# Low parts and products of the recurrence strips on VectorE, squares of a on ScalarE

**Trace summary.** One profiled execution on the slowest core, in us unless ns is written; L12 is line 12 of the kernel. 1 busy time (PEld: TensorE's weight loads), 2 busy tenths in 40 slices (PEclk: granted clock), 3 DMA queues, 4 the chain that ended last, 5 costly groups with the idle time before them and its releaser, 6 DMA issues.

```text
span 2783.6 us, 42154 instructions
## 1 busy us (share of the span) xinstructions
PE 2694.4 (97%) x15030; PEld 2346.1 (84%) x15030; DVE 1726.3 (62%) x1724; ACT 1364.2 (49%) x1540; POOL 516.3 (19%) x206
## 2 busy tenths in 40 slices
PE   8999899999999899999999997999999999999998
PEld 7787777888888688888888886878988888888887
DVE  6666787323224465666666667797666666666666
ACT  5566556444344344444444444466554454444444
POOL 4665565444444310000000001000000000000000
PEclk9999999999999999999999999999999999999999
DMA  6344444556555345555555552543455555555554
GB/s 245 136 174 169 167 166 151 197 189 204 178 191 186 124 159 196 181 189 190 184 194 192 182 182 91 195 140 128 157 182 185 185 181 191 193 194 189 187 183 159
DMA packets 132287, 491.81 MB, mean 177 GB/s; under 512 B 14688, under 2 KB 14688, under 8 KB 132192
## 3 DMA queue, kind: packets, MB, share of 16 engines
q1 hardware_dynamic: 132192, 490.52, 52.0%
HBM read 488.36 MB, written 2.10 MB: 176 GB/s over the span
## 4 chain that ended last, share of the span: by engine, by line
PE 85%; DVE 7%; issue 3%; ACT 3%; POOL 1%; DMA 1%; ACTq 0%; SPq 0%; DVEq 0%; POOLq 0%
PE ps_b L345 22%; PE ps_a L345 21%; PE ps_b L349 11%; PE ps_a L349 11%; PE ps_b L431 3%; PE ps_b L433 3%; PE ps_b L432 3%; PE ps_a L431 2%; PE ps_a L432 2%; PE ps_a L433 2%; DVE w_lo L1079 2%; PE ps_a L482 1%; PE ps_b L659 1%; DVE bconv L1481 1%; ACT w_hi L711 1%
## 5 line engine op out<-in xcount | busy, mean ns | idle before, releaser
L711 ACT ACTIVATE w_hi<-w_raw 128x1024 fp32r<-128x1024 f32 (+1 forms) x908 | 970.1, 1076 | 1207.9 <-PE ps_b L349 395.9
L1079 DVE TENSOR_TENSOR w_lo<-w_raw,w_hi 128x1024 fp32r<-128x1024 f32 (+1 forms) x758 | 962.6, 1288 | 725.1 <-ACT w_hi L711 717.6
L1675 POOL TENSOR_TENSOR w_lo<-w_raw,w_hi 128x1024 fp32r<-128x1024 f32 (+1 forms) x150 | 425.7, 2841 | 462.9 <-ACT w_hi L711 460.4
L345 PE MATMUL ps_b<-xx,w_hi 128*128 128x512 f32 x1184 | 306.0, 401 | 23.9 <-DVE xx L1103 9.5
L345 PE MATMUL ps_a<-xx,w_hi 128*128 128x512 f32 x1120 | 286.3, 398 | 13.1 <-DVE xx L1103 9.3
L345 PEld LDWEIGHTS ps_b<-xx,w_hi 128*128 128x128 f32 x1184 | 219.0, 194 | 65.3 <-issue 20.2
L345 PEld LDWEIGHTS ps_a<-xx,w_hi 128*128 128x128 f32 x1120 | 204.4, 192 | 51.4 <-issue 9.7
L345 PE MATMUL ps_b<-ff,w_hi 128*128 128x512 f32 x864 | 216.3, 392 | 0.0
L345 PE MATMUL ps_a<-ff,w_hi 128*128 128x512 f32 x864 | 216.3, 392 | 0.0
L1732 POOL TENSOR_TENSOR squares<-squares 128x1024 f32<-128x1024 f32 x6 | 15.2, 2538 | 1042.8 <-ACT squares L879 1042.8
L349 PEld LDWEIGHTS ps_b<-xx,w_lo 128*128 128x128 f32 x1184 | 163.2, 193 | 30.4 <-DVE w_lo L1079 19.1
(11 more groups left out here) (276 smaller groups left out, 3879.5 us busy)
## 6 DMA issues: line engine op xcount, KB each, us to landing
w_raw<-w_dram SPq DMA_DIRECT2D x836, 512.0 KB, 4.0
w_raw<-w_dram SPq DMA_DIRECT2D x72, 640.0 KB, 4.3
zz<-x_dram SPq DMA_DIRECT2D x4, 512.0 KB, 6.6
out_dram<-res SPq DMA_DIRECT2D x4, 512.0 KB, 2.6
const<-const_dram SPq DMA_DIRECT2D x1, 449.0 KB, 10.4
prm<-prm_dram SPq DMA_DIRECT2D x1, 308.0 KB, 9.9
```

What stands on the lines that cost most here:

```text
L345: nc.tensor.matmul(group[:, j, :], w_hi[:, r, o * P:o * P + P], moving(src, at + k), start=k == 0, stop=False)
L711: act.activation(w_hi[:, r, 0:width], w_raw[:, r, 0:width], ACT.Copy).then_inc(hi_done, 1)
L1079: dve.tensor_tensor(w_lo[:, r, 0:width], w_raw[:, r, 0:width], w_hi[:, r, 0:width].bitcast(F32), ALU.subtract).then_inc(lo_even if r % 2 = ...
L1675: pool.tensor_tensor(w_lo[:, r, 0:width], w_raw[:, r, 0:width], w_hi[:, r, 0:width].bitcast(F32), ALU.subtract).then_inc(lo_odd, 1)
```

**Starting point.**

- Median of 3 runs: 2782.46 us (2780.19 to 2785.17)
- Profiled execution: 2785.43 us, its span 2783.6 us
- TensorE matmul busy over the span: 2694.4 us (97%)
- VectorE busy: 1726.3 us (62%)
- ScalarE busy: 1364.2 us (49%)
- GpSimd busy: 516.3 us (19%), nearly all in the first 35% of the span
- TensorE busy in 140 to 210 us (recurrence): 66.04 of 70 us
- TensorE busy in 560 to 630 us (merge strips): 70.00 of 70 us

**Task.**

```python
u = centred_dwconv(lru_x, lru_conv_w, lru_conv_b, LRU_CONV_LEFT)          # 4 taps
# for each direction (forward, backward):
r = sigmoid(einsum('bshd,hde->bshe', uh, w_a) + b_a)
i = sigmoid(einsum('bshd,hde->bshe', uh, w_x) + b_x)
log_a = -LRU_C * r * softplus(-lam)
a = exp(log_a)
gated_x = sqrt(-expm1(2.0 * log_a)) * (i * u)
h[t] = a[t] * h[t - 1] + gated_x[t]                                        # a scan over tokens
...
y_lru = einsum('bsw,wd->bsd', h_fwd + h_bwd, w_lru_out)
v = centred_dwconv(conv_cg * conv_x, sc_conv_w, sc_conv_b, SHORT_CONV_LEFT)
y_conv = einsum('bsc,cd->bsd', conv_bg * v, w_conv_out)
merged = sigmoid(g_lru) * y_lru + sigmoid(g_conv) * y_conv
```

**Patch.** GpSimd makes no low parts, products or squares any more. VectorE makes the low parts of all four slots; in a round they are placed one by one, with the other work of VectorE spread between them. The products of the input gate with u move to VectorE, the squares of a to ScalarE. Exp and tanh go direction by direction with a piece's high part between them, and the second strip of a round takes its PSUM banks one at a time, in the order in which ScalarE frees them.

```diff
@@ TensorE, strip
-                    for o, (k, j) in enumerate(tiles[first:first + main]):
+                    in_turn = list(enumerate(tiles[first:first + main]))
+                    if free_bank is not None and p == 0:
+                        in_turn.sort(key=lambda o: o[1][1])
+                    for o, (k, j) in in_turn:
                         if j == 0:
                             need(k)
-                        if k == 0 and j == SN - 1 and free_last is not None:
-                            free_last()
+                        if k == 0 and free_bank is not None:
+                            free_bank(j)
...
-                strip(q + 2, e + 1, other, xx, KT, nothing, free=lambda: pe.wait_ge(gate_out, 8 * s - 1),
-                      free_last=lambda: pe.wait_ge(gate_out, 8 * s))
+                strip(q + 2, e + 1, other, xx, KT, nothing, free_bank=lambda j: pe.wait_ge(gate_out, 8 * s - 3 + j))
@@ ScalarE, three
                 split(q + 3, 0)
-                of_r(aa, s, ACT.Exp).then_inc(a_ready, 1)
+                of_r(aa, s, ACT.Exp, 0)
                 split(q + 3, 1)
+                of_r(aa, s, ACT.Exp, 1).then_inc(a_ready, 1)
                 split(q + 3, 2)
-                of_r(tt, s, ACT.Tanh).then_inc(tanh_ready, 1)
+                of_r(tt, s, ACT.Tanh, 0)
                 split(q + 3, 3)
+                of_r(tt, s, ACT.Tanh, 1).then_inc(tanh_ready, 1)
                 split(q + 4, 0)
+                act.wait_ge(a_ready, s)
+                act.wait_ge(tanh_ready, s)
+                for way in range(2):
+                    last = act.activation(gates[:, :, way, 0, :], aa[:, way, :, :], ACT.Square)
+                last.then_inc(sq_ready, 1)
+                split(q + 4, 1)
                 if conv:
                     hi_of(uu[:, :, 0:S], uf[:, :, :], u_made, s + 1, u_hi)
-                splits(q + 4, N8, (1, 2, 3))
+                splits(q + 4, N8, (2, 3))
@@ VectorE
-            def los(q, width=N8, slots=(0, 2)):
+            def los(q, width=N8, slots=range(RING)):
@@ VectorE, three (the new order; before: low parts of even slots only)
+                def low(p):
+                    wide = p // 4 < 2 or p // 4 >= 6 and not last_heads
+                    lo(q + p // 4, p % 4, N10 if wide else N8)
+                def times_u(heads):
+                    for way in range(2):
+                        own.done(dve.tensor_tensor(gates[:, heads, way, 1, :], gates[:, heads, way, 1, :],
+                                                   uf[:, heads, :], ALU.mult))
...
+                for p in range(5, 9):
+                    low(p)
+                dve.wait_ge(gate_out, 8 * s - 4)
+                times_u(slice(0, 2))
+                low(9)
+                low(10)
+                low(11)
...
                     total(e, main, padded[:, :, 2:2 + S])
+                low(12)
+                dve.wait_ge(gate_out, 8 * s)
+                times_u(slice(2, 4))
+                low(13)
...
+                    conv_u(s, 0)
+                    conv_u(s, 1)
+                low(14)
...
+                low(18)
+                one_less(1).then_inc(one_minus, 1)
+                low(19)
...
                     total(e + 1, other, padded[:, :, 2:2 + S])
+                low(20)
+                low(21)
                 dve.wait_ge(root_ready, s)
+                own.need()
+                for way in range(2):
+                    own.done(dve.tensor_tensor(tt[:, way, :, :], tt[:, way, :, :], gates[:, :, way, 1, :], ALU.mult))
+                low(22)
+                own.need()
+                scans(0, slice(None))
+                low(23)
+                scans(1, slice(None, None, -1))
+                low(24)
...
                                   ALU.add).then_inc(h_sum, 1)
+                low(25)
+                low(26)
+                lo_of(hh[:, heads_now, S:2 * S], gates[:, :, 0, 0, :], hh[:, heads_now, 0:S], s, h_hi, h_lo)
+                low(27)
...
                     times(e + 2, main, padded[:, :, 2:2 + S], vg=False)
+                    low(28)
                     own.need()
                     conv_v(s - 1)
@@ GpSimd
-                los(q + 1, N10)
-                pool.wait_ge(gate_out, 8 * s - 4)
-                times_u(slice(0, 2))
-                los(q + 2)
-                pool.wait_ge(gate_out, 8 * s)
-                times_u(slice(2, 4))
-                los(q + 3)
...
-                    last = pool.tensor_tensor(gates[:, :, way, 0, :], aa[:, way, :, :], aa[:, way, :, :], ALU.mult)
-                last.then_inc(sq_ready, 1)
-                los(q + 4)
-                los(q + 5)
-                los(q + 6, wide)
```

More of the change, by code:

```diff
@@ L196, in build @@
         gate_out = sem("gate_out")
-        iu_ready, a_ready, sq_ready = sem("iu_ready"), sem("a_ready"), sem("sq_ready")
+        a_ready, sq_ready = sem("a_ready"), sem("sq_ready")
         tanh_ready, one_minus, root_ready = sem("tanh_ready"), sem("one_minus"), sem("root_ready")
@@ L327, in strip @@
             def strip(q, e, group, src, kt, need, per=8, gates_of=None, gates_in=None, nout=SN, free=None,
-                      free_last=None, r0=0, ks=None, at=0):
+                      free_bank=None, r0=0, ks=None, at=0):
                 tiles = [(k, j) for k in ks or range(kt) for j in range(nout)]
@@ L740, in _, with of_r @@
             halves(1, 16, GA)
-            def of_r(dst, s, function):
+            def of_r(dst, s, function, way):
                 for hd in range(SN):
[L745 to L748, removed]
+                    c = way * HT + hd - 4 + 4 * s
+                    last = act.activation(dst[:, way, hd, :], gates[:, hd, way, 0, :], function,
+                                          scale=decay[:, ds(c, 1)])
                 return last
@@ L798, in plain @@
                 halves(e, 4 * q + 8, group, nout)
-            for b in range(4):
-                v_hi(b)
             def gate(q, banks, which):
@@ L821, in merge_strips @@
                 gate(q + 2, GB[:, 0:2, :], 1)
-            splits(35)
+            for r in range(RING):
+                split(35, r)
+                v_hi(r)
             splits(36, N10)
-            act.wait_ge(iu_ready, 10)
             gate(34, GA[:, 0:2, :], 0)
@@ L1114, in _ @@
             for b in range(4):
-                if b % 2 == 0:
-                    lo(0, b)
+                lo(0, b)
                 lo_of(xx[:, 4 * b:4 * b + 4, S:2 * S], zz[:, 4 * b:4 * b + 4, :], xx[:, 4 * b:4 * b + 4, 0:S],
@@ L1152, in _, with conv_u @@
             dve.memset(sink[:, :, :, :], 0.0).then_inc(h_lo, 1)
-            los(2)
-            def conv_u(s):
-                taps = []
+            los(2, N8, (0, 1, 2))
+            u_taps = [None] * SN
+            def conv_u(s, k):
                 for hd in range(SN):
[L1159 to L1171, removed]
+                    y, x, w = uf[:, hd, :], padded[:, hd, k:k + S], column("lru_w", k * HT + hd + 4 * s)
+                    if k == 0:
+                        ins = dve.tensor_scalar(y, x, w, column("lru_b", hd + 4 * s), ALU.mult, ALU.add)
+                    else:
+                        own.need(u_taps[hd])
+                        ins = dve.scalar_tensor_tensor(y, x, w, y, ALU.mult, ALU.add)
+                    if k == 3 and hd == SN - 1:
+                        ins.then_inc(u_made, 1)
+                    else:
+                        u_taps[hd] = own.done(ins)
             def conv_v(b):
@@ L1198, in _ @@
             total(0, GB, padded[:, :, 2:2 + S])
-            conv_u(0)
-            lo(3, 0)
+            lo(2, 3)
+            for k in range(4):
+                conv_u(0, k)
+            los(3, N8, (0, 1))
             lo_of(uu[:, :, S:2 * S], uf[:, :, :], uu[:, :, 0:S], 1, u_hi, u_lo)
-            lo(3, 2)
+            los(3, N8, (2, 3))
             los(4, N10)
@@ L1209, in three, with scans, one_less @@
                 main, other = (GA, GB) if odd else (GB, GA)
-                lo(q + 1, 2, N10)
-                los(q + 2)
+                heads_now = ds(4 * s - 4, 4)
+                def low(p):
[5 more added lines that the diff above has]
+                                                   uf[:, heads, :], ALU.mult))
+                def scans(way, order):
+                    for hd in range(SN):
+                        own.done(dve.tensor_tensor_scan(gates[:, hd, way, 0, order], aa[:, way, hd, order],
+                                                        tt[:, way, hd, order], 0.0, ALU.mult, ALU.add))
+                def one_less(way):
+                    return dve.scalar_tensor_tensor(tt[:, way, :, :], gates[:, :, way, 0, :], 1.0, tt[:, way, :, :],
+                                                    ALU.add, ALU.mult)
+                for p in range(5, 9):
[5 more added lines that the diff above has]
+                low(11)
                 if last_heads:
@@ L1216, in three @@
                     total(e, main, padded[:, :, 2:2 + S])
-                lo(q + 3, 0)
```

(103 more changed lines are left out.)

**Forecast.** Rounds were taken as bound by TensorE being fed; about 8 us a round leave, the handover wait and clock come back, net 5 us, 25 us in five rounds: 2757 us, 8 in 10 between 2741 and 2773.

**After the run.** New time over old: 0.9863, so faster.

The changed kernel takes 2745.04 us (2741.89 to 2747.25, 4 runs) against 2782.97 us: 37.9 us less, ratio 0.9863 with a 95% interval of 0.9846 to 0.988. The predicted time was 2757 us, in a range of 2741 to 2773 us.

A forecast was written before the change was run, and what follows sets the result against it.

The forecast's parts named there:

- GpSimd's work held VectorE's up by about as much as it took off it: Recurrence rounds: VectorE gains 12 x 1.3 us of low parts and 2.5 us of products, loses about as much stretch; near 62 us.
- the 3.96 us wait: Recurrence round: TensorE's wait of 3.96 us for a low part that stood behind the scans leaves the path.
- its small sibling: Recurrence round: a like wait of 1.4 us for a low part leaves the path.
- the gates' wait: Recurrence round: most of the 1.25 us wait for the gates' bank leaves the path.
- the wait would come back at the handover: Before the strip is turned over: the first gate matmul's 1.19 us wait grows to about 3.5 us, plus about 1 us of clock.
- The count of the chain: Low 24 to 27, the sum and h's low part one after the other before the strip's turnover, 1.2 to 1.5 us each.
- the start would be even: Start of the kernel, where VectorE also has the decay series: about even.
- the merge strips would stay: Merge strips: TensorE is full already, so they stay as they are.
- ScalarE had room for the squares: Recurrence round: ScalarE takes two squares of about 1 us at 49.3 us busy, off the path.
- 1 to 2 us a round were lost to the clock: Recurrence round, kernel before: beside 7.7 us idle, 1 to 2 us go to matmuls at the lower clock after a gap.
- The side that was feared: Every round: VectorE falls behind at the scans, TensorE waits 9 us more than it saves over all, 2791 us; slower 0.05.

**Why the prediction was right, and which term was too large.**

The main cause. Each round of the recurrence has one chain of VectorE work (one minus, product, scans, sum, the low parts between them, the handover of the strip's PSUM banks), and TensorE waits for its links or its end. With GpSimd idle no VectorE instruction with two SBUF inputs has to stand behind one of GpSimd's any more, and the chain ends 27.8 us after the third strip begins, not 33.8 us. That took a round from 83.1 to 76.4 us, and with the rearranged order it took the kernel from 2782.97 to 2745.04 us. With GpSimd's work gone but VectorE's order kept coarse as before, the kernel took 2754.55 us: 29.6 us under the kernel before on that chip, of which the one-by-one banks are 3.4 us by the trace (five waits of 1.24 us that became 0.56). That leaves 26 us for taking GpSimd's work away (29.6 - 3.4) and about 9.5 us for laying the low parts out piece by piece, whose interval just touches that of the whole change. The banks' share was read, not run alone, and that exp and tanh now go direction by direction was not separated from the 26 us.

- **That GpSimd's work held VectorE's up by about as much as it took off it:** right. The 1932 ns of a low part of VectorE in the kernel before is a mean over a stretch in which GpSimd was idle for part of the time, so it understates what a low part beside GpSimd took. Moving twelve low parts and four products a round onto VectorE left it busy for 60.5 us, 61.5 before, where 62 was forecast. With GpSimd made busy again on a block that nobody reads, VectorE's busy time went to 86.5 us and the round to 95 us. With only the odd low parts put back on GpSimd the kernel took 2761.42 us, though no matmul waited for one of them in the four whole rounds.
- **That the 3.96 us wait, its small sibling and most of the gates' wait would go:** right. No low part is waited for, and the gates' bank costs 0.56 us for 1.25.
- **That the wait would come back at the handover:** right in kind, too large in size, and this is the term that was off. The count of the chain gave about 3.5 us and 1 us of slower clock. The trace shows 2.55, 1.41, 2.55 and 2.64 us, with a granted clock of 1.00 behind the first three and 0.63 behind the last. So a round gained 6.8 us in the mean, not 5. The last round, which hands nothing over to gate matmuls, gained 7.8 us up to the merge strips, and not 5.
- **That the start would be even and the merge strips would stay:** two small misses, 2.7 us of gain by the point where the first round's gates free their bank, and 2.2 us between the first merge matmul and the norm, where a wait of 1.83 us for a low part is gone. With them the gain was 37.9 us and not 25, so the measured time lies near the lower end of the range that was given.
- **That ScalarE had room for the squares:** right; two take 1.04 us each and its busy time went from 49.3 to 51.4 us.
- **That 1 to 2 us a round were lost to the clock:** right, at its upper end. Of the 6.7 us of a round, 4.6 us were idle time (7.7 to 3.1 us) and 2.1 us are TensorE's busy time, 75.4 to 73.3 us for the same 432 matmuls.
- **The side that was feared,** a VectorE too full to keep up, did not come. The run with GpSimd busy shows how near it lies: VectorE at 86 of 95 us, and TensorE waiting for low parts up to 5.9 us.

Two shorter explanations fall. That the squares came late behind GpSimd's low parts is true, but with the squares alone moved to ScalarE the kernel gained 9.7 us (2774.39 us): the low-part waits shrank to 0.45 and 0.62 us, and the handover wait grew from 1.19 to 4.42 us. And the new order alone does not explain it: with the order new and the odd low parts on GpSimd 16.4 us are missing. The parts overlap in one chain, so their gains are not to be added as if each stood alone.

**What to carry to other kernels.**

Before work is given to GpSimd to relieve VectorE, look in the trace for VectorE instructions with two SBUF inputs that end about their own duration after one of GpSimd's: there the helper can cost more than it saves, and VectorE can do the helper's work without being busy for longer. When several waits of TensorE hang on one chain, measure the chain from a fixed point to its last link; taking away one wait only shows the next one. Put what others wait for, here the first scans' low part and the sum, ahead of low parts that have pieces to spare; the piece-by-piece order was worth about 9.5 us here, at the edge of what the runs can tell apart.

**What the runs showed of the hardware that was not expected.**

With both engines at work back to back, each VectorE step waited for one instruction of GpSimd. GpSimd ran four instructions of 1024 elements (9.95 us), and four VectorE steps of 256 elements, 0.48 us each alone, took 10.15 us beside them. It goes the other way too. In the kernel before, a low part of GpSimd took 5.50 us, where it takes 2.40 us when nothing holds it up, while VectorE's steps and low part beside it kept their own durations:

```profile
264.75 4.83 DVE L1165 SCALAR_TENSOR_TENSOR uf<-padded,prm,uf 128x256 f32<-128x256 f32 x12
267.49 5.50 POOL L1675 TENSOR_TENSOR w_lo<-w_raw,w_hi 128x1024 fp32r<-128x1024 f32 x1 [5.03 <-ACT w_hi L711]
269.51 1.21 DVE L1079 TENSOR_TENSOR w_lo<-w_raw,w_hi 128x1024 fp32r<-128x1024 f32 x1
```

So the number of SBUF inputs does not tell by itself how long an instruction takes; in these rows it hangs on which engine was at work first. Nor is one SBUF tensor input always safe. The strip addition from PSUM took 1.22 us with GpSimd at work or idle, but this `tensor_scalar`, 0.18 us otherwise, took 2.37 us beside a low part of GpSimd:

```profile
30.18 2.40 POOL L1675 TENSOR_TENSOR w_lo<-w_raw,w_hi 128x1024 fp32r<-128x1024 f32 x1 [3.19 <-ACT w_hi L711]
30.25 2.37 DVE L1143 TENSOR_SCALAR series<-series 128x40 f32<-128x40 f32 x1
```

TensorE's clock fell behind the longer gaps. Busy time by stretch in the kernel before, behind the gap of 3.96 us that ends at 304.38 us, and in the kernel after, behind the gap of 2.55 us that ends at 289.88 us and the gap of 2.64 us that ends at 366.40 us:

```profile
304.30:306.00 1.70, 1.62 (x9) 1.62 (x10) 1.70 (x4) 0.00 (x0) 0.00 (x0) 0.70 0.23 48
306.00:309.00 3.00, 3.00 (x10) 2.33 (x10) 3.00 (x4) 0.68 (x1) 0.00 (x0) 0.60 0.98 379
```

```profile
289.80:292.00 2.20, 2.12 (x12) 1.91 (x13) 1.25 (x2) 1.11 (x1) 0.00 (x0) 1.00 0.98 330
366.40:371.00 4.60, 4.60 (x18) 3.88 (x19) 3.25 (x5) 3.39 (x4) 0.00 (x0) 0.63 0.47 163
```

The mean of 0.6 to 0.7 is a mix of the two levels, 1.2 and 2.4 GHz. All four whole rounds before had such a gap of 3.94 to 3.96 us, with 0.50 to 0.67 behind it; of the four rounds after only the last had a slower clock behind its gap, and it took 78.06 us where the round before it took 76.41 us. The length of the gap alone does not decide it: a gap of 2.64 us in the fourth round of the kernel with GpSimd made busy had 1.00 behind it, and a gap near 61 us had 0.61 behind it before (2.06 us) and 1.00 after (2.04 us). What decides was not looked into. So a wait that shrinks from 4 to 2.5 us can give back more than the difference.
